# Attention moved in between the column tiles of the input projection

**Profile.** The page is one execution under the profiler, slowest core; times in us unless marked ns, Lnnn a source line. Parts: engine busy times, 40 slices in busy tenths (PEclk is TensorE's granted clock), DMA queues, the critical chain, the costliest instruction groups (busy, mean ns, idle before and its releaser), DMA issues.

```text
span 3062.6 us, 49317 instructions
## 1 busy us (share of the span) xinstructions
PE 2816.8 (92%) x20846; PEld 2664.4 (87%) x20846; DVE 1435.4 (47%) x2517; ACT 828.4 (27%) x1769; POOL 615.1 (20%) x295
## 2 busy tenths in 40 slices
PE   6998768989999999999999976699899999999997
PEld 6997636879899999999999965378789999999996
DVE  6345749885522222222363465797772222222224
ACT  4012643533211111111320044435241111111112
POOL 2320001034122222121123201000342212211223
PEclk9999967999999999999999998689999999999998
DMA  3111000033111111111221010001331111111111
GB/s 127 59 42 51 1 28 8 29 123 99 49 42 55 49 45 46 49 49 42 72 85 49 28 52 28 7 3 29 134 108 49 42 49 49 44 46 42 50 48 56
DMA packets 56746, 157.88 MB, mean 52 GB/s; under 512 B 9296, under 2 KB 24656, under 8 KB 55760
## 3 DMA queue, kind: packets, MB, share of 16 engines
q1 hardware_dynamic: 53360, 150.50, 15.2%
q0 software_dynamic: 3168, 4.23, 0.5%
HBM read 137.17 MB, written 17.54 MB: 51 GB/s over the span
## 4 chain that ended last, share of the span: by engine, by line
PE 77%; DVE 15%; ACT 4%; issue 3%; DMA 0%; SPq 0%; DVEq 0%; POOL 0%; ACTq 0%
PE bank L1636 22%; PE bank L1638 21%; PE bank L1637 21%; DVE a_stats L1125 1%; PE bank L1809 1%; PE bank L1933 1%; PE bank L2013 1%; PE bank L1712 1%; DVE n_square_sum L1473 1%; DVE a_scores L1104 1%; DVE c_NT L1254 1%; PE bank L1749 1%; PE bank L1829 1%; ACT n_squares L602 1%; PE bank L1657 1%
## 5 line engine op out<-in xcount | busy, mean ns | idle before, releaser
L1636 PE MATMUL bank<-act_high,w_high 128*128 128x344 f32 x3504 | 1139.9, 325 | 34.0 <-POOL w_low L505 24.8
L1638 PE MATMUL bank<-act_high,w_low 128*128 128x344 f32 x3504 | 1124.2, 321 | 0.0
L1637 PE MATMUL bank<-act_low,w_high 128*128 128x344 f32 x3504 | 1123.7, 321 | 0.0
L505 POOL TENSOR_TENSOR w_low<-w_raw,w_high 128x1024 fp32r<-128x1024 f32 x206 | 531.4, 2586 | 1662.7 <-ACT w_high L595 1658.6
L1636 PEld LDWEIGHTS bank<-act_high,w_high 128*128 128x128 f32 x3504 | 664.3, 190 | 42.4 <-POOL w_low L505 25.6
L1637 PEld LDWEIGHTS bank<-act_low,w_high 128*128 128x128 f32 x3504 | 663.0, 189 | 5.5 <-issue 2.9
L1638 PEld LDWEIGHTS bank<-act_high,w_low 128*128 128x128 f32 x3504 | 663.5, 189 | 0.0
L1495 DVE TENSOR_TENSOR f_mid<-f_silu,bank 128x344 f32<-128x344 f32 x132 | 67.8, 513 | 853.8 <-PE bank L1638 853.8
L1596 DVE TENSOR_TENSOR resid<-bank,resid 128x344 f32<-128x344 f32 x528 | 270.6, 516 | 209.3 <-PE bank L1638 209.3
L595 ACT CAST w_high<-w_raw 128x1024 fp32r<-128x1024 f32 x206 | 213.4, 1046 | 511.0 <-PE bank L1638 506.9
L1636 PE MATMUL bank<-f_mid_high,w_high 128*128 128x344 f32 x1056 | 341.2, 323 | 4.0 <-DVE resid L1596 4.0
(11 more groups left out here) (282 smaller groups left out, 2797.4 us busy)
## 6 DMA issues: line engine op xcount, KB each, us to landing
w_raw<-wts SPq DMA_DIRECT2D x206, 512.0 KB, 3.6
resid<-x SPq DMA_DIRECT2D x4, 1376.0 KB, 10.5
att_keep<-act_low SPq DMA_DIRECT2D x2, 2064.0 KB, 7.3
act_low<-att_keep POOLq DMA_DIRECT2D x6, 688.0 KB, 5.4
x_keep<-resid SPq DMA_DIRECT2D x3, 1376.0 KB, 5.7
o_y<-resid SPq DMA_DIRECT2D x3, 1376.0 KB, 5.7
resid<-x SPq DMA_DIRECT2D x4, 516.0 KB, 7.7
resid<-x_keep SPq DMA_DIRECT2D x4, 516.0 KB, 7.2
```

Of the source, the lines that this page charges most:

```text
L505: eng.tensor_tensor(wl[s][:, :], raw[s][:, :], wh[s][:, :].bitcast(F32), ALU.subtract).then_inc(w_low, 1)
L1636: mm(out, wh[s][:, wcols], act_h, start=start, stop=False)
L1637: mm(out, wh[s][:, wcols], act_l, start=False, stop=False)
L1638: return mm(out, wl[s][:, wcols], act_h, start=False, stop=stop)
```

**Timings so far.**

| what | value |
|---|---|
| median of 3 runs (lowest to highest) | 3063.97 us (3062.68 to 3064.51) |
| the profiled execution's own time | 3064.43 us |
| its span, first to last instruction | 3062.6 us, mean granted TensorE clock 0.953 |
| PE, PEld busy | 2816.8 us (92%), 2664.4 us (87%) |
| DVE, ACT, POOL busy | 1435.4 us (47%), 828.4 us (27%), 615.1 us (20%) |
| projection's matmuls, layer 0 and layer 1 | from 19 to 276 us, and from 1530 to 1784 us |
| prompt and decode attention, layer 0 | 276 to 397 us |
| clock in slices of 76.6 us | full but for two slices in each layer, 0.6 to 0.8 there |

**Computes.**

```
h    = rmsnorm(x) ; proj = h @ w_in          # 2592 columns: r, k, v, three low-rank inputs, then q, k, v of the attention
ya   = rwkv7(token_shift(proj[:1824]))       # 8 heads, a recurrence over the tokens
q, k = rope(q), rope(k)                      # 8 query heads, 2 key/value heads, 64 wide
yb   = sliding-window attention with a learned sink, window 128:
       prompt: per block of 128 queries against 256 keys; decode: 1 query against 128 cached keys
x   += concat(ya, yb) @ w_out
x   += (silu(h2 @ w_gate) * (h2 @ w_up)) @ w_down,  h2 = rmsnorm(x)
```

**Patch.** The 21 column tiles are computed in a new order, `ORDER`: v, k and q of the attention first (places u = 0 to 5), then tiles 7 to 14, then 0 to 6; the weights are laid out in that order on the host. From place 7 on, every (u, c) is a slot s = 0 to 41. In slot s, behind the 24 matmuls of the projection tile, PE does the scores of half block s (one key head, four query heads, 128 queries), the transposes of half block s-2 and the product with the values of s-3, for 16 half blocks. The decode attention stands in slots 20 to 28. The slots' tiles use two PSUM banks (6, 7) in turn in place of six. Rope comes in places 2 to 6. The shift of a tile comes one place later, in two parts; the columns at the edges are done in two groups, of tiles 7 to 14 in slot 24, of 0 to 6 at the end. Scores, probabilities and values lie where `proj` tiles 0 to 6 will come. The keys for the other half of the partitions are copied by two transfers (`ks`), and values are transposed once per layer, so that a value matmul has 64 columns of weights and the two heads of a pair write to the two halves of the partitions; before, each head had zero-padded weights of 128 columns, in as many matmuls. The result goes into `proj` tiles 15 to 18; from slot 29 on ACT copies each to its high part, POOL subtracts, and SP writes both to DRAM. POOL reads the high part back (2 MB, one transfer) when the projection is over, the low part as before. Tanh and the gate's sigmoid are done in slots 31 and 34. The first two blocks' halves (i = 0, 1) skip the keys before the sequence. The decay and a weights are stored without their zero halves.

```diff
+ORDER = (20, 19, 17, 18, 15, 16, 7, 8, 9, 10, 11, 12, 13, 14, 0, 1, 2, 3, 4, 5, 6)
+ATT_UNIT = 7
+NSLOT = 3 * (NIN - ATT_UNIT)
 WIN = 128
 NBLK = NP_ // WIN
+NHALF = 2 * NBLK
...
+        ks = at("a_k_swapped", T, EX + 2824)
+        att_tmp = at("a_high_tmp", T, EX + 2824, F32R)
...
+        ROPE_OF = {2: 4, 3: 2, 4: 3, 5: 0, 6: 1}
+        ROPE_AT = lambda u, c: () if u not in ROPE_OF else {0: (), 1: (0, 1), 2: (2,)}[c]
+        DEC_QZ, DEC_S, DEC_VT, DEC_PT, DEC_PV, DEC_PLACE = 20, 22, 23, 26, 27, 28
+        HIGH_AT = {29: 0, 32: 1, 35: 2, 38: 3}
+        slot_of = lambda u, c: 3 * (u - ATT_UNIT) + c
...
+        win_bank = lambda u, c: 3 * (u % 2) + c if u < ATT_UNIT else 6 + slot_of(u, c) % 2
...
+                eng.wait_ge(scalar_steps, e.at(f"n1_sq2{KT - 1}"))
+                eng.wait_ge(vector_steps, e.at(f"n1_low2{KT - 1}"))
+                if l:
+                    eng.wait_ge(spill, e.at("spill"))
...
+                eng.dma_start(amask[:, :], d["amask"][:, 256:512]).then_inc(mask_in, e.load("mask_in", "mask_in"))
                 for k in range(6, NIN):
+                    if k == 9:
+                        eng.wait_ge(vector_steps, e.at("rq_add42"))
+                        for h in range(2):
+                            eng.dma_start(ks[HEAD[1 - h], :], proj[HEAD[h], 19, :]).then_inc(keys_in, e.load("keys_in", "keys_in" if h else None))
+                        eng.dma_start(row("o_pk"), proj[:, 19, NP_ - WIN:NP_]).then_inc(k_out, e.load("k_out"))
+                        eng.dma_start(row("o_pv"), proj[:, 20, NP_ - WIN:NP_]).then_inc(k_out, e.load("k_out", "k_out"))
+                    if k == 19:
+                        eng.wait_ge(tensor_steps, e.at(f"a_pv{NHALF - 1}"))
+                        eng.dma_start(Kw[:, :, 0:127], row("kwin").rearrange("p (b t) -> p b t", b=8)).then_inc(window_in, e.load("window_in"))
...
+                kept_tile = lambda n, k: d[n].rearrange("p (k t) -> p k t", k=4)[:, k, :].bitcast(F32)
+                for k in range(4):
+                    eng.wait_ge(scalar_steps, e.at(f"att_high{k}"))
+                    eng.dma_start(kept_tile("att_high_keep", k), att_tmp[:, :].bitcast(F32)).then_inc(att_high_out, e.load("att_high_out", f"att_high_out{k}"))
+                    eng.wait_ge(pool_steps, e.at(f"att_low{k}"))
+                    eng.dma_start(kept_tile("att_keep", k), proj[:, 15 + k, :]).then_inc(att_low_out, e.load("att_low_out", f"att_low_out{k}"))
+                    if k == 2:
+                        eng.wait_ge(tensor_steps, e.at("win_mm182"))
+                        eng.dma_start(wda[:, :], row("wda")).then_inc(lora_in, e.load("lora_in", "lora_in"))
+                eng.wait_ge(tensor_steps, e.at("win_mm192"))
+                eng.dma_start(smask[:, :], d["smask"]).then_inc(smask_in, e.load("smask_in", "smask_in"))
...
+                def att_low(k):
+                    eng.wait_ge(scalar_steps, e.at(f"att_high{k}"))
+                    v = proj[:, 15 + k, :]
+                    eng.tensor_tensor(v.bitcast(F32R), v, att_tmp[:, :].bitcast(F32), ALU.subtract).then_inc(pool_steps, e.step(f"att_low{k}"))
                 for k in range(3, NIN):
                     fill_low(l, k)
-
+                    if k == NIN - 2:
+                        att_low(0)
+                for k in range(1, 4):
+                    att_low(k)
...
+                eng.wait_ge(att_high_out, e.at("att_high_out3"))
+                eng.wait_ge(att_low_out, e.at("att_low_out3"))
                 eng.wait_ge(k_out, e.at("k_out"))
-                eng.sem_inc(pool_idle, 1)
                 eng.memset(lw[:, :, :, 0], 0.0).then_inc(pool_steps, e.step("lw_zero"))
+                eng.dma_start(hh[:, 4:8, :], d["att_high_keep"].rearrange("p (k t) -> p k t", k=4)).then_inc(att_high_back, e.load("att_high_back", "att_high_back"))
+                eng.wait_ge(vector_steps, e.at("edge_put"))
...
+                def att_exp(i):
+                    k0 = 0 if i > 1 else WIN
+                    eng.wait_ge(vector_steps, e.at(f"a_negmax{i}"))
+                    for j in range(4):
+                        v = sm[i % 4][:, j, k0:256]
+                        a(v, v, ACT.Exp, bias=st(i, 1, j), accum_out=st(i, 3, j)).then_inc(scalar_steps, e.step())
+                    a(st(i, 4, 0, 4), st(i, 2, 0, 4), ACT.Exp).then_inc(scalar_steps, e.step(f"a_exp{i}"))
...
+                    if s in HIGH_AT:
...
+                        eng.copy(att_tmp[:, :], proj[:, 15 + k, :]).then_inc(scalar_steps, e.step(f"att_high{k}"))
+                    if s == 31:
+                        eng.wait_ge(vector_steps, e.at("edge_high"))
+                        a(proj[0:64, 12, :], proj[0:64, 12, :], ACT.Tanh).then_inc(scalar_steps, e.step("tanh"))
+                    if s == 34:
+                        a(proj[:, 13:15, :], proj[:, 13:15, :], ACT.Sigmoid).then_inc(scalar_steps, e.step("sig_gate"))
...
+                    if o == 0:
+                        eng.wait_ge(vector_steps, e.at("edge_put"))
+                        eng.wait_ge(shift_out, e.at("shift_out"))
...
-                a(proj[:, 13:15, :], proj[:, 13:15, :], ACT.Sigmoid).then_inc(scalar_steps, e.step("sig_gate"))
...
+                def att_denominator(i):
+                    k0 = 0 if i > 1 else WIN
+                    eng.wait_ge(scalar_steps, e.at(f"a_exp{i}"))
+                    tt(st(i, 3), st(i, 3), st(i, 4), ALU.add).then_inc(vector_steps, e.step())
+                    eng.wait_ge(vector_steps, e.mine())
+                    eng.reciprocal(st(i, 5), st(i, 3)).then_inc(vector_steps, e.step(f"a_recip{i}"))
+                    eng.wait_ge(vector_steps, e.mine())
+                    v = sm[i % 4][:, 0, k0:256]
+                    ts(v, v, st(i, 5, 1), None, ALU.mult).then_inc(vector_steps, e.step(f"a_scaled_low{i}"))
+                def att_scores(i):
+                    k0 = 0 if i > 1 else WIN
+                    if i == 0:
+                        eng.wait_ge(mask_in, e.at("mask_in"))
+                    if i > 3:
+                        eng.wait_ge(tensor_steps, e.at(f"a_pt{i - 4}"))
+                    eng.wait_ge(tensor_steps, e.at(f"a_s{i}"))
+                    for h in range(2):
+                        stt(sm[i % 4][:, h:h + 3:2, k0:256], bank[h][:, :].rearrange("p (j t) -> p j t", j=2)[:, :, k0:256], SCALE,
+                            bcast(amask[:, k0:256], 1, 2), ALU.mult, ALU.add).then_inc(vector_steps, e.step(f"a_sc{i}" if h else None))
+                    eng.wait_ge(vector_steps, e.mine())
+                    eng.tensor_reduce(st(i, 0), sm[i % 4][:, :, k0:256], AX.X, ALU.max).then_inc(vector_steps, e.step())
+                    eng.wait_ge(vector_steps, e.mine())
+                    tt(st(i, 0), st(i, 0), sink_of(i), ALU.max).then_inc(vector_steps, e.step())
+                    eng.wait_ge(vector_steps, e.mine())
+                    tt(st(i, 2), sink_of(i), st(i, 0), ALU.subtract).then_inc(vector_steps, e.step())
+                    ts(st(i, 1), st(i, 0), -1.0, None, ALU.mult).then_inc(vector_steps, e.step(f"a_negmax{i}"))
...
+                        if 0 <= s - 1 < NHALF:
+                            att_denominator(s - 1)
+                        eng.wait_ge(tensor_steps, e.at(f"win_mm{u}{c}"))
+                        tt(proj[:, k, cs(c)], bank[win_bank(u, c)][:, 0:CW], rstd[:, c, :], ALU.mult).then_inc(vector_steps, e.step(f"win_ev{u}{c}"))
+                        if 0 <= s < NHALF:
+                            att_scores(s)
+                        if 0 <= s - 2 < NHALF:
+                            att_probs(s - 2)
...
+                        if s == 24:
+                            edges(7, 15, "edge_high")
+                        if u > 6 and c == 1:
+                            shift_dif(u - 1)
+                        if u > 6 and c == 2:
+                            shifted(u - 1)
+                shift_dif(NIN - 1)
+                shifted(NIN - 1)
+                edges(0, 7, "edge_put")
...
+                def att_scores(i):
...
+                    for p in range(2):
+                        for h in range(2):
+                            keys = slice((n - 1) * WIN + k0, (n + 1) * WIN)
+                            last = mm(bank[h][:, 256 * p + k0:256 * p + 256], proj[HEAD[h], 15 + 2 * g + p, n * WIN:(n + 1) * WIN],
+                                      proj[HEAD[h], 19, keys] if g == h else ks[HEAD[h], keys], start=True, stop=True)
+                    last.then_inc(tensor_steps, e.step(f"a_s{i}"))
+                def att_probs(i):
+                    if i:
+                        eng.wait_ge(vector_steps, e.at(f"a_ptc_low{i - 1}"))
+                        eng.wait_ge(scalar_steps, e.at(f"a_ptc_high{i - 1}"))
+                    eng.wait_ge(vector_steps, e.at(f"a_scaled_low{i}"))
+                    eng.wait_ge(scalar_steps, e.at(f"a_scaled_high{i}"))
+                    for j in range(4):
+                        for w in range(0 if i > 1 else 1, 2):
```

(37 more changed lines are left out.)

660 lines of the change are left out of this document (258 added, 402 removed).

**Forecast.** PE bounds the projection while no engine fills the attention; overlapping them removes 120.9 us and puts back 66.5 per layer. With -2.4 behind the projection, -56.8 per layer, -113.6 for two: 2951 us, range 2928 to 2985 (own range 2940 to 2963).

**After the run.** Run time went down by 3.9%.

The changed kernel takes 2944.4 us (median of 4 runs, 2943.99 to 2946.77) beside 3064.24 us for the one before (4 runs): a ratio of 0.9611 with a 95% interval of 0.9594 to 0.9627. I had forecast 2951 us with a range of 2928 to 2985 us. The profiled execution has a span of 2942.6 us.

What follows compares the result with a forecast made beforehand.

Steps and rivals of the forecast that it cites:

- twelve full slots: Projection slots 4 to 15 with attention behind each tile: 7.1 us each instead of 3.77, 40.0 us per layer.
- `lora` to first STREAM_TRANSPOSE: Stage behind the projection: squares +0.5, gate's sigmoid -1.8, clock -1; net -2.4 us per layer, -6 to +4.
- The price removed: Stretch from the projection's end to the first `lora` matmul: 120.9 us per layer on the path, all taken away.
- PE's sum: PE's work in a full slot: tile 3.77, scores 1.1, transposes 0.97, values 1.1; 6.9 us.
- the loop: DVE and ACT from one take-out to the next in a full slot, masks to scaling: 6.4 us.
- the surcharge: Full slot taken as 7.1 us, 0.15 to 0.2 over PE's sum; ACT's projection work could push the exponentials back.
- rival A: DVE and ACT bound the slots, POOL's splits holding DVE: 8.1 us per slot, 2979 us; chance 0.17.
- The values: Value products of a half block, 16 records on PE: 1.1 us with alternating halves, bounds 0.9 and 1.8.
- Rival B: PE's slot dearer by 0.7 to 1.3 us: no overlap of halves, stops at shape changes, or both; 2971 to 2990 us; chance 0.14.
- Rival D: Two banks tie each slot's tile to the previous slot's softmax, no overlap: 11.8 us per slot, 3112 us; chance 0.03.
- `edge_put`: DVE's edge work behind the last projection tile: done after 5.4 to 5.7 us, covered since the sigmoid began at 6.7.
- the squares' later start: POOL's squares behind the projection begin after `edge_put`, 6 us after it, and end at 13.5 us: +0.5 us per layer.

Runs made afterwards that it cites:

- experiments 1 to 4: Against the changed kernel (2944.4 us): half the value products left out, 2940.8 us; shorter maximum and scaling, 2942.8; both edits, 2929.3; POOL's weight splits doubled, 2965.5.
- experiment 2: Changed kernel with the maximum over 128 of 256 keys and the first head's scaling over 128 only: 2942.8 us against 2944.4.
- experiment 6: Changed kernel with the tile of slot s waiting for the take-out of s-1 instead of s-2: 2973.6 us against 2944.4.
- experiment 11: Changed kernel with the last shift moved forward, decay scans behind the norm's reciprocals and norm matmuls by row group: 2932.4 us against 2944.4.

**Why the prediction was right.**

The result lies 7 us below the forecast and within its own range of 2940 to 2963 us. By the terms of the sum, layer 0:

| term | predicted | measured |
|---|---|---|
| slots 0 to 3, over plain tiles | 7 | 20.80 - 4 x 3.77 = 5.7 |
| twelve full slots | 40.0 | 85.89 - 12 x 3.77 = 40.7 |
| slots 16 to 18 | 5.2 | 17.14 - 3 x 3.77 = 5.8 |
| decode attention | 10.5 | 46.82 - 10 x 3.77 = 9.1 |
| transposes of the values, stalls | 4 | 64.6 - 61.3 = 3.3 |
| last take-out against before | 66.5 | 340.98 - 276.36 = 64.6 |
| `lora` to first STREAM_TRANSPOSE | -2.4 | 82.6 - 84.6 = -2.0 (layer 1: -4.0) |

- **The price removed** was the 120.9 us between two rows of the chain, and it went in full. The method (read the stage's price off the chain, then price a slot engine by engine) held.
- **The slot.** PE's sum was to be 6.9 us and is 7.08; the loop was to be 6.4 and is 6.35; I said 7.1, it is 7.07 in the steady slots and 7.16 over all twelve; PE was idle for 1.5 us in slots 4 to 18, below my limit of 5. But the reason I gave for the surcharge, ACT's own work, was not the one, and the number held in part by luck. Two things lie there that I had priced otherwise. A tile between attention groups costs PE 3.97 us and not 3.77. And POOL's hold on DVE lifts the loop from 6.35 to 7.06 us; I had it as rival A, on top of 7.1, when it belonged inside. The two come out level (experiments 1 to 4).
- **The values** were to cost 1.1 us by the ratio of the recurrence's rows, bounds 0.9 and 1.8. They cost 1.02, and 1.89 without alternating halves. Rival B's other half, stops at changes of shape, is there, but the sum is only 0.14 us over the forecast's 6.94, not 0.6, since the transposes' 0.97 us, a distance from start to start, and the scores' 1.14, a duration, held most of such stops already. In the kernel of experiment 2, slots 16 and 17 have no scores, and transposes of the tile's own shape (128*128) follow it:

```profile
229.31 1.09 PE L1721 MATMUL bank<-a_probs_t,a_values_t 128*64 128x128 f32 x16
230.34 0.43 PE L1645 MATMUL bank<-act_high,w_high 128*128 128x344 f32 x1
...
234.22 1.03 PE L1704 MATMUL bank<-consts,a_scores 128*128 128x128 f32 x8
```

  This tile takes 234.22 - 230.34 = 3.88 us: 0.11 more than a plain one, behind values of 64 columns, and 0.09 less than the 3.97 us where scores of 64 rows follow. Each change of shape at a tile's border costs some 0.1 us, and the border to the transposes, without such a change, shows none. By the Trainium skill (TensorEngine Tiling (Array Packing), Key Properties) a change of tiling mode drains the engine; this trace agrees that a change costs time, with these 0.1 us.
- **Rival D** priced a tie that the code doesn't have; made real as a wait for the take-out of s-1 it costs 29 us and not some 150, and for another reason (experiment 6).
- **Behind the projection** I had `edge_put` at 5.4 to 5.7 us (it is 5.3), hidden, and the squares' later start at +0.5 us (with -1.8 and -1 that adds up to -2.3; I wrote -2.4). Here the working was thin: the squares took 9.52 us and not 7.54, because they now run beside DVE's scans (7.49 us in layer 0 of experiment 11, where the scans come later), and with the shift ahead of them they are the chain. The terms nearly cancelled: norm matmuls of 5.37 us for 18 records at the full clock, where 24 took 8.99 before, paid for it.
- **The extra 7 us**: 1.9 and 2.7 us per layer from the slots (decode, first slots, stalls), none from the stage in layer 0 and 1.6 in layer 1, where `lora`'s last group ran partly at the full clock (2.48 us for seven records that took 3.76 elsewhere). The start of the kernel differs by about 1 us from run to run.

**What to carry to other kernels.**

When work moves under a stage that another engine bounds, price one repetition on every engine, and the loop across engines too; where two of these come out within a few per cent, removing work from one shows little, and only removing from both does. Take each engine's sum from start to start in the new neighbourhood: a group can cost more between groups of another shape than among its own. Put what GpSimd does with SBUF into that loop, as one hold of some DVE instruction, as long as the GpSimd instruction, for each of them (so it was in every steady slot here), and look at what a later or earlier start of it will run beside. Behind a filled stage, look at the tail of its last tile: whatever the other engines still owe it is on the path, and it can be worked off in parts before the last part arrives.
